# Recurrent mixer: products of constants between the batches of the chunk solve and in its last batch

**Profiler page.** One profiled execution on the slowest core, in us unless ns is written; L12 is line 12 of the kernel. 1 busy time (PEld: TensorE's weight loads), 2 busy tenths in 40 slices (PEclk: granted clock), 3 DMA queues, 4 the chain that ended last, 5 costly groups with the idle time before them and its releaser, 6 DMA issues.

```text
span 1669.9 us, 47451 instructions
## 1 busy us (share of the span) xinstructions
PE 1541.5 (92%) x21652; PEld 1190.4 (71%) x21652; DVE 609.4 (36%) x943; ACT 255.1 (15%) x530; POOL 115.3 (7%) x180
## 2 busy tenths in 40 slices
PE   5989999999999688999989997698999999999986
PEld 2146446557864377999986443498999999999972
DVE  4745656652045675655633306300010010000005
ACT  2020000000014344121200003110001001000023
POOL 0002222220000001212100000000000000000000
PEclk9989999999998897999987998799999999999998
DMA  9989999994130010000021933169999999999921
GB/s 358 425 309 386 321 331 341 348 374 156 52 125 0 0 52 6 4 4 4 4 91 46 360 123 136 66 264 355 396 381 401 401 381 402 399 394 389 401 116 50
DMA packets 95978, 381.98 MB, mean 229 GB/s; under 512 B 12946, under 2 KB 45969, under 8 KB 66817
## 3 DMA queue, kind: packets, MB, share of 16 engines
q1 hardware_dynamic: 77266, 313.25, 48.1%
q0 software_dynamic: 18432, 67.12, 10.9%
q10 hardware_dynamic: 176, 0.05, 0.0%
HBM read 378.26 MB, written 2.13 MB: 228 GB/s over the span
## 4 chain that ended last, share of the span: by engine, by line
PE 83%; DVE 8%; DMA 4%; ACT 2%; issue 2%; SPq 0%; DVEq 0%; ACTq 0%
PE bank L2063 21%; PE bank L1573 18%; PE bank L1772 11%; PE bank L2094 10%; PE bank L1942 6%; PE bank L1576 3%; DMA arena<-in_mod_w_dram 3%; PE bank L2039 2%; PE bank L1542 2%; PE bank L1779 1%; PE bank L1675 1%; PE bank L1629 1%; PE bank L1649 1%; PE bank L2118 1%; DVE arena L1130 1%
## 5 line engine op out<-in xcount | busy, mean ns | idle before, releaser
L2063 PE MATMUL bank<-arena 128*64 128x96 f32 x8192 | 345.3, 245 | 4.1 <-DVE arena L1484 2.1
L2063 PEld LDWEIGHTS bank<-arena 128*64 128x64 f32 x8192 | 342.8, 136 | 5.0 <-issue 5.0
L1573 PE MATMUL bank<-arena 128*128 128x256 f32 (+2 forms) x928 | 298.3, 483 | 1.3 <-ACT arena L721 1.3
L1573 PEld LDWEIGHTS bank<-arena 128*128 128x128 f32 (+1 forms) x928 | 175.5, 189 | 123.2 <-issue 108.9
L1772 PE MATMUL bank<-arena 64*64 64x32 f32 (+2 forms) x5952 | 212.7, 234 | 21.4 <-DVE arena L1232 12.1
L1772 PEld LDWEIGHTS bank<-arena 64*64 64x64 f32 x5952 | 207.3, 149 | 32.4 <-DVE arena L1232 13.0
L1034 DVE SCALAR_TENSOR_TENSOR arena<-arena 128x1024 f32<-128x1024 f32 x128 | 163.8, 1285 | 105.2 <-DMA arena<-in_mod_w_dram 104.2
L1490 DVE TENSOR_TENSOR arena<-arena,bank 128x192 f32<-128x192 f32 x32 | 11.3, 354 | 461.9 <-ACT arena L965 461.9
L2094 PE MATMUL bank<-arena 128*64 128x96 f32 x4096 | 172.3, 246 | 2.4 <-issue 2.4
L2094 PEld LDWEIGHTS bank<-arena 128*64 128x64 f32 x4096 | 170.2, 137 | 2.8 <-issue 2.8
L1942 PE MATMUL bank<-arena 128*128 128x512 f32 x256 | 111.9, 595 | 0.0
(11 more groups left out here) (310 smaller groups left out, 1098.5 us busy)
## 6 DMA issues: line engine op xcount, KB each, us to landing
arena<-in_exp_w_dram SPq DMA_DIRECT2D x192, 1024.0 KB, 6.8
arena<-in_mod_w_dram POOLq DMA_DIRECT2D x128, 512.0 KB, 6.5
arena<-in_mod_w_dram SPq DMA_DIRECT2D x16, 2048.0 KB, 10.2
arena<-in_w_in_dram SPq DMA_DIRECT2D x15, 2048.0 KB, 16.7
arena<-in_w_out_dram SPq DMA_DIRECT2D x12, 768.0 KB, 6.8
arena<-parked_rows SPq DMA_DIRECT2D x1, 4096.0 KB, 15.7
arena<-in_w_out_dram SPq DMA_DIRECT2D x4, 1024.0 KB, 4.7
arena<-in_mla_w_uq_dram SPq DMA_DIRECT2D x1, 3072.0 KB, 9.8
```

The source lines that it names most:

```text
L1573: last = nc.tensor.matmul(bank[n % 8][0:w, 0:t1 - t0], wring[g % 3][:, k, j:j + w], xT[:, k, t0:t1], start=(k == 0), stop=(k == KT - 1))
L2063: last = nc.tensor.matmul(bank[2 * (f // 2) + w][q, (f % 2) * WIN:(f % 2 + 1) * WIN], ering[(2 * (k // 4) + w) % 6][:, k % 4, f * P:(f + 1 ...
```

**Timings so far.**

- median of 3 runs: 1670.85 us (1664.21 to 1672.91)
- profiled execution, its own time: 1671.82 us
- its span: 1669.9 us
- mean granted TensorE clock: 0.949
- TensorE busy: 1541.5 us, 92% of the span
- VectorE busy: 609.4 us, 36%
- ScalarE busy: 255.1 us, 15%
- TensorE's share of the chain that ended last: 83%

**Reference program.**

```python
def rwkv7_scan(r, w, k, v, kk, a, state0):
    def step(S, inp):
        r_t, w_t, k_t, v_t, kk_t, a_t = inp
        sa = jnp.einsum('bhvk,bhk->bhv', S, -kk_t)
        S = (S * w_t[:, :, None, :] + sa[..., None] * (kk_t * a_t)[:, :, None, :]
             + v_t[..., None] * k_t[:, :, None, :])
        return S, jnp.einsum('bhvk,bhk->bhv', S, r_t)
    ...
def bi_scan(f, s0_fwd, s0_bwd):
    r, v, kk, w, a, kd, _ = f
    yf, sf = rwkv7_scan(r, w[:, :, 0], kd[:, :, 0], v, kk, a[:, :, 0], s0_fwd)
    yb, sb = rwkv7_scan(flip(r), flip(w[:, :, 1]), flip(kd[:, :, 1]), flip(v), flip(kk),
                        flip(a[:, :, 1]), s0_bwd)
    return yf + flip(yb), sf, sb
```

**Modification.** A new function `idle` issues products of two constants, the identity and a matrix of ones, to the PSUM bank that the next item will write, once the item that was there before has been taken out. Nothing reads what they write, and the next item overwrites it. In slot 9 of each batch, ahead of the next batch's first round, there are three; in the last batch there are two in each slot below 9. Where no item follows, there are none.

```diff
+            def idle(n, nxt):
+
+                if nxt < len(items):
+                    _, _, engine, count = items[nxt - 2]
+                    pe.wait_ge(sem(f"rw_item_{engine}"), count)
+                    for _ in range(n):
+                        nc.tensor.matmul(bank[nxt % 2][:, 0:P], ident, ones, start=True, stop=True)
+
+            def items_until(it, slot):
+
+                return 1 + max(n for (i, k), ns in slots.items() if (i, k) <= (it, slot) for n in ns)
+
             def filler(it, slot):
 
                 m = 2 * (it - 1) + slot // 3
@@
                 for n in slots.get((it, slot), ()):
                     item(n)
+                if it == NB - 1 and slot < 9:
+                    idle(2, items_until(it, slot))
+                elif slot == 9:
+                    idle(3, items_until(it, slot))
```

**Effect.** New time over old: 0.9874, so faster.

The kernel became faster: 1647.23 us median (1646.24 to 1649.68) against 1668.59 us before on the same chip, a ratio of 0.9874 with a 95% interval of 0.9843 to 0.9905, or 21.4 us less. The profiled executions differ by 23.8 us of span (1646.1 against 1669.9), and the mean granted clock rose from 0.949 to 0.967.

A forecast was written before the change was run, and what follows sets the result against it. The prediction took TensorE as the bound, through its 64-row products. Seams 9 us plus the last batch's net 3 us (7 less 3.8) gave 12 to 13 us, so 1657 us, between 1645 and 1668.

The forecast's parts named there:

- The seams: Between batches: three products fit into TensorE's 1.05 us gap, most seams keep full clock, one or two don't; 9 us gained.
- the 14 us that half clock cost: From 675 to 859 us: mean clock 0.91, some 33 us at half clock, each losing about 0.42 us of work.
- Its 25 and 43 products per us: TensorE's issue rate after the seam at 706 us: 25 products per us at 1.2 GHz instead of 43.
- The loss it drew from them: TensorE from 675 to 859 us: each us at half clock loses about 0.42 us of work.
- The last batch: Stall at 867 us stays, clock still falls, wider products bring it back sooner: 7 us less 3.8, net 3 us.
- The price of the products: In the last batch, 14 added products cost 3.8 us at full clock.
- The other side: Clock falls anyway, half-speed products add 4 us at seams, 7 us in last batch: 1681 us; slower given 0.10.

**Why the prediction was right in direction, and where it failed.**

**The main cause of the gain is TensorE's clock.** In the kernel before, TensorE stood idle for 1.05 us at most seams between two batches of the recurrent mixer, waiting for VectorE. Behind that gap the granted clock fell from 2.4 to 1.2 GHz for 3 to 7 us, and in the profiled execution the last batch ran at a mean clock of 0.65. With products of constants in the gaps the clock is 1.00 in six of seven batches, and between the two profiled executions the seven became 22.9 us shorter: six by 10.0 us, the last by 12.9. Products in the same places with the same waits, cut down to 64 by 64 by 2 columns, gave nothing (1673.5 us against 1666.1 before), so it is the work in the gap and not the added instructions or waits. Over 85 executions of the kernel before and of seven changed ones, time and mean granted clock go together: 0.01 of clock with 14.6 us, correlation -0.98.

The Trainium skill, in "TensorE: Matmul & The Clock Gate", section "The HAM clock gate (the 'warmup' mystery)", puts it so: "the default state is throttled, and activity releases the throttle". The traces agree in that products which nothing reads held the clock at 1.00 where it fell without them.

**The seams: right in mechanism, sized low.** The prediction said that three products fit into 1.05 us and leave less than the 0.35 us gap in mid-batch, that most seams would then keep the clock and one or two longer ones would not, worth 9 us of the 14 that half clock cost up to the entry of the last batch. Measured: 0.94 us of products, 0.19 us left, six of seven seams held, the long one (2.12 us before, 1.26 us after) didn't; 10.0 us in six batches and 2.0 us more at the entry of the last one (48.68 to 46.67 us with the seams' products alone), 12.0 us in all. It asked for more filling than was needed: one product, with 0.63 us left, held at three seams of three, in one execution. Its 25 and 43 products per us are records, two to a product, and hold those that the edges of a window cut. The loss it drew from them, 0.42 us of work in each us at half clock, stands: the same 112 records took 6.24 us at half clock and 3.48 at full clock, a loss of 0.44.

**The last batch: wrong in mechanism, and mis-sized.** In the last batch TensorE stands idle for some microseconds while the output weights and the layer's input are transferred. The prediction said that this stall would stay, since products can't run while nothing is issued, that the clock would fall all the same, that the products behind it would bring it back sooner, and that all this was worth 3 us net. In the traces the stall did not stay: 3.05 us became 0.78, the clock did not fall, and the batch became 12.9 us shorter, 10.9 of them by its own products (46.67 us with the seams' products alone, 35.79 with both). The step that failed is to take the stall for a fixed length. What is fixed is nearer to its end. In the six traces with a single wait there, TensorE resumes 10.4 to 10.8 us after the transfers of the output weights are issued: 10.7 us without products in the last batch (844.98 to 855.70), 10.6 with them (847.06 to 857.69). The kernel before has two waits, which end 6.0 and 12.2 us after that issue, and so has the one with the last batch's products alone (7.5 and 13.2 us).

Products ahead of that point let TensorE arrive later at a place where it would have had to wait anyway. With products in slots 0 to 2 only, which take 1.9 us, the stall is 0.82 us instead of 2.88, the batch takes 33.7 us and the time is 1645.4 us. With products in slots 3 to 6 only, the stall is 2.59 us, the clock falls, the batch takes 42.7 us and the time is 1654.0 us. What the prediction counted on, the products behind the stall, is a cost of 2.1 us where the clock holds.

By medians the last batch's products are worth less than in the traces: the seams' products alone gave 1652.05 us, 14.0 less than before, and both together 1647.23, 4.8 us less again; the last batch's products alone gave 5.7. Half of the executions with the seams' products alone were about as quick as the changed kernel.

What TensorE waits for in the stall is narrowed down by the traces, and not tested by a run that moves the transfers. Beside the data on queue q1, packets of 16 KB of the kind "instruction" come on queue q8: 51 of them from 640 to 900 us of the kernel before, where TensorE's records number 12,837 and those of all other engines under 1000. In the changed kernel the data queue is busy ahead of the wait's end, and no such packet comes for 7 us; then one comes (packets, MB, share of 16 engines, from 848.3 to 855.4 us and from 855.4 to 856.5):

```profile
q1 hardware_dynamic: 352, 2.13, 81.8%
```

```profile
q1 hardware_dynamic: 54, 0.44, 97.6%
q8 instruction: 1, 0.02, 5.6%
```

It has landed at 856.41 us, and TensorE resumes at 857.69. All ten such waits in the eight traces end 1.25 to 1.50 us after a packet of this kind has landed. The Trainium skill, in "Runtime: NRT & Kernel Launch", section "Instruction fetch mechanics", says that an engine's sequencer fetches its next block of instructions over a DMA queue of its own while it executes the current one. The traces agree with a stall of TensorE for a late block of its own instructions; that the data transfers made it late fits and is not shown.

**That the time lies in the range is partly luck.** Forecast 1657 us (1645 to 1668), measured 1647.2, near the lower end. The gain was forecast as 12 to 13 us (which gives 1658 to 1659 from the median of 1670.85) and came out as 21.4. Both terms were short: the seams 9 us against 12.0 in the traces, the last batch 3 against 10.9, and the second for a reason that the prediction had excluded. The price of the products came out as forecast, 3.9 us against 3.8 for the 14 in the last batch, but those ahead of the stall cost next to nothing. The other side, that the clock falls all the same and the products run at half speed (1681 us), did not come: in the profile of the changed kernel the last batch has 1.00.

**What is open.** The kernel before ran between 1657.6 and 1674.8 us over 25 executions, and the one with the seams' products alone in two groups, 1642 to 1648 and 1656 to 1658 us. The clocks of these executions (0.961 to 0.966, and 0.955 to 0.959) point to the fall in the last batch, which would come in some and not in others; the quicker group was not traced, so whether its stall is shorter or the clock holds through it stays open.

**What to carry to other kernels.**

Look at the granted clock in windows behind every short wait of TensorE on the path, not only at the length of the wait: here a batch behind a gap of 1.05 us took 1.5 to 3.0 us more than with the gap filled. Products that nothing reads can fill a gap for which there is no useful work, where the wait is longer than they are; count the rest of the gap in the trace, and try fewer (one was enough at the seams where it was tried). Where the end of a wait does not depend on the engine that waits, work that fits ahead of it is nearly free and work put behind it is not (33.7 us for the last batch against 35.8 with products behind the stall too). And time enough executions: one trace showed 10.9 us for the last batch's products, the medians 4.8.

**What the runs showed of the hardware that was not expected.**

- A gap alone does not decide. Seams with 0.18 to 0.64 us left held the clock every time, in all traces; with 0.73 us left behind very short products, and with 1.05 us and none, the clock fell every time. But 1.26 to 1.28 us behind three full products fell in three kernels and held in a fourth, where the batch behind it took 26.5 us instead of 28.0. In the last batch, waits of 2.0 to 2.9 us were followed by half clock in four traces, and waits of 0.6 to 1.4 us in the other four were not.
- A busy share of TensorE near 1 says little at the lower clock. In the 28 us behind the stall the trace of the kernel before shows it busy for 27.75 us at 0.51. The stretch from the first product of the gates to the output projection took 25.9 us there (871.37 to 897.26); with the clock held, and products only ahead of the stall, the same work took 14.9 us (857.34 to 872.21). The Trainium skill, in "Perfetto Trace Analysis", section "Identifying the Most-Contended Engine", calls the busy share of matmuls no good measure of how close a kernel is to the limit, because they are pipelined; in this trace the clock is a second reason.
- Once low, the clock of the last batch did not come back for 28 us in the kernel before, with TensorE shown busy for 27.75 of them, where behind the seams it came back in 3 to 7 us.
